# Output-product units inside the last head pairs of a Mamba-2 scan, first loads by token tile, and an expert scatter in rounded parts

### What is the reference?

```
# first block, layer 0: Mamba-2 mixer
zxbcdt = u @ w_in                       # z (2048), xbc (4096), dt (32 heads)
xbc = silu(causal_conv(xbc)); xs, B, C = split(xbc)
dt = softplus(dt_raw + dt_bias)
y = chunked_scan(xs * dt, dt * a, B, C) # 32 heads of 64, groups of 4 heads
y = (y + xs * d_skip) * silu(z)
y = y * rsqrt(mean(y*y over each of 8 groups of 256) + eps) * norm_w
mix = y @ w_out                         # 2048 -> 1024
h = layer_norm(alpha * h + mix)         # then MLP, attention layer, MLP
# second block: modulated norms, attention + delta rule, then the experts
# 4 groups of 8 experts; each token goes to one group, two of its experts
for g in range(4):
    y = y + sum_e comb[:, g, e] * (silu(t @ gate[g,e]) * (t @ up[g,e])) @ down[g,e]
x = x + g2 * y ; out = rms_norm(x)
```

### What was edited?

1. **Start.** SP first loads 128 columns of `const` (the identity), then `h` as two transfers, one for each token tile; the rest of `const` follows after unit 1. Unit 0 is split in two column halves, and the first `half_T` waits for its half alone.
2. **Between in stage and scan.** The `da` products follow `z_half(0, 0)` directly; four groups of xs transposes, `z_half(0, 1)`, the other four, then `z_half(1, 0)`; `z_half(1, 1)` moves behind `running(1)`. ACT and DVE do the splits of units 20 and 21 later, behind the first decay arguments.
3. **Scan's end.** The out stage's order of units becomes 0, 4, 1, 5, 2, 6, 3, 7. Units 0 and 4 are done as four tiles, one behind `head_y` of each of the pairs 12 to 15. Splits of places 28 and 29 stand in pairs 13 and 15, those of 30 and 31 among the last norm steps.
4. **Scatter.** `group_y` is made in two halves and split into `group_y_hi` and `group_y_lo`; the scatter matrix is fp32r, and each float32 product becomes two fp32r products. The halves move to steps n = 3 and 5.

```diff
+         "out": [("out", n) for n in (0, 4, 1, 5, 2, 6, 3, 7)],
+OUT_BANKS = ((1, 7), (2, 3))
+X_BANKS = (4, 0, 2, 3)
@@ SP
-            sp.dma_start(h[:, :, :], x.rearrange("(t p) d -> p t d", p=P)).then_inc(S["x_in"], 16)
-            sp.dma_start(const[:, :], consts).then_inc(S["x_in"], 16)
+            sp.dma_start(const[:, 0:P], consts[:, 0:P]).then_inc(S["x_in0"], 16)
+            sp.dma_start(h[:, 0, :], x[0:P, :]).then_inc(S["x_in0"], 16)
+            sp.dma_start(h[:, 1, :], x[P:T, :]).then_inc(S["x_in1"], 16)
...
-                if u == 0:
+                if u == 1:
+                    sp.dma_start(const[:, P:], consts[:, P:]).then_inc(S["const_in"], 16)
                     sp.dma_start(col[:, :], cols).then_inc(S["const_in"], 16)
@@ ACT
-            for j in range(AHEAD):
+            act.wait_ge(raw_ready[0], 16)
+            for c in range(2):
+                A(unit_half(hi[0], c), unit_half(raw[0], c), ACT.Copy).then_inc(S[("first_hi", "w_hi_done")[c]], 1)
+            for j in range(1, AHEAD):
                 split(j)
...
-            z_read(0)
             act.wait_ge(S["small_mm"], 1 + 1)
             A(csT_hi[:, :], PS[0:32, 6, 0:T], ACT.Copy).then_inc(S["csT_done"], 1)
-            z_read(1)
+            z_read(0)
...
+                if hp == 0:
+                    z_read(1)
...
+                if hp in (13, 15):
+                    split(at("out") + hp // 2 - 6 + AHEAD)
...
-            for g in range(4, GROUPS):
-                y_high(g)
+            y_high(4)
+            y_high(5)
+            split(at("out") + 2 + AHEAD)
+            y_high(6)
+            y_high(7)
+            split(at("out") + 3 + AHEAD)
...
+                def y_high(g):
+                    for c in range(2):
+                        act.wait_ge(S["yg_sb"], 2 * g + c + 1)
+                        A(ygh[:, 512 * c:512 * c + 512], yg[:, 512 * c:512 * c + 512], ACT.Copy).then_inc(S["yg_hi"], 1)
@@ PE
             z_half(0, 0)
-            z_half(0, 1)
...
-            z_half(1, 0)
-            z_half(1, 1)
-            pe.wait_ge(S["small_read"], 2)
...
+            for n in range(4):
+                x_rows(n)
+            z_half(0, 1)
+            for n in range(4, 8):
+                x_rows(n)
+            z_half(1, 0)
+            pe.wait_ge(S["small_read"], 2)
             pe.wait_ge(S["x_read"], 8)
...
             running(0)
             running(1)
+            z_half(1, 1)
...
+            def out_early(i):
+
+                pe.wait_ge(*((S["z_done"], 7 + i) if i < 2 else (S["d_read"], PAIRS - 3 + i)))
+                last = out_tile(4 * (i // 2), i % 2)
+                if i % 2:
+                    last.then_inc(S["unit_done"], 1)
...
                 head_y(hp)
+                if hp >= 12:
+                    out_early(hp - 12)
...
             group_sums(GROUPS - 2)
-            pe.wait_ge(S["cb_read"], GROUPS)
-            pe.wait_ge(S["z_done"], 8)
-            out_unit(0)
+            out_unit(1)
             group_scale(GROUPS - 2)
             group_sums(GROUPS - 1)
-            out_unit(1)
+            out_unit(5)
             group_scale(GROUPS - 1)
-            for n in range(2, 6):
-                out_unit(n)
-            last_two(lambda n, t: out_tile(6 + n, t))
+            out_unit(2)
+            out_unit(6)
+            last_two(lambda n, t: out_tile(3 + 4 * n, t))
...
                     for c in range(2):
-                        last = mm(PS[:, 5 + c, :], scatter[:, g, t * P:(t + 1) * P], yg[:, 512 * c:512 * c + 512],
-                                  start=True, stop=True)
+                        pe.wait_ge(S["yg_lo"], 2 * g + c + 1)
+                        for n, part in enumerate((ygh, ygl)):
+                            last = mm(PS[:, 5 + c, :], scatter[:, g, t * P:(t + 1) * P],
+                                      part[:, 512 * c:512 * c + 512], start=n == 0, stop=n == 1)
...
-                    if nt == 1 and g and n in (2, 3):
-                        scatter_half(g - 1, n - 2)
+                    if nt == 1 and g and n in (3, 5):
+                        scatter_half(g - 1, n // 2 - 1)
@@ DVE
-            split(at("in", 16) + AHEAD)
...
-            split(at("in", 17) + AHEAD)
...
             decay_arg(1)
+            split(at("in", 16) + AHEAD)
             for hp in range(PAIRS):
...
+                if hp == 0:
+                    split(at("in", 17) + AHEAD)
...
+                if hp in (13, 15):
+                    split(at("out") + hp // 2 - 6 + AHEAD)
...
+            y_low(5)
+            split(at("out") + 2 + AHEAD)
+            y_norm(6)
...
-                    tt(yg[:, :].rearrange("p (c n) -> p c n", c=2), PS[:, 3:5, :],
-                       mod[:, 5, :].rearrange("p (c n) -> p c n", c=2), ALU.mult).then_inc(S["yg_sb"], 1)
+                    for c, s in halves():
+                        tt(yg[:, s], PS[:, 3 + c, :], mod[:, 5, s], ALU.mult).then_inc(S["yg_sb"], 1)
+
+                def y_low(g):
+                    for c, s in halves():
+                        dve.wait_ge(S["yg_hi"], 2 * g + c + 1)
+                        tt(ygl[:, s], yg[:, s], ygh[:, s].bitcast(F32), ALU.subtract).then_inc(S["yg_lo"], 1)
```

More of the change, by code:

```diff
@@ L83 @@
 MLP_ORDER += [30, 31]
-STAGE = {"vkq": [("v", 0), ("v", 1), ("v", 2), ("k", 0), ("q", 0), ("v", 3)] + [(n, k) for k in range(1, 4) for n in ("k", "q")],
+STAGE = {"out": [("out", n) for n in (0, 4, 1, 5, 2, 6, 3, 7)],
+         "vkq": [("v", 0), ("v", 1), ("v", 2), ("k", 0), ("q", 0), ("v", 3)] + [(n, k) for k in range(1, 4) for n in ("k", "q")],
          "o": [("o", n) for n in (0, 2, 1, 3)],
@@ L302, in build @@
         gather = mem("gather", 160, [P, 4, TT, P])
-        scatter = mem("scatter", 164, [P, 4, T])
+        scatter = mem("scatter", 164, [P, 4, T], F32R)
         slots = mem("slot_numbers", 181, [P, P])
@@ L506, in mod_read @@
                       ).then_inc(S["mod_read"], 1)
-            plain_splits("out", 7)
+            for i in range(4, 7):
+                split(at("out") + i + AHEAD)
             tile_high(1, 0, 0)
@@ L512, in _ @@
             rows_high(0, 0)
-            plain_splits("out", 1, 7)
+            split(at("out") + 7 + AHEAD)
             mlp(0)
@@ L755, in moe @@
                         group_high(g + 1, n // 2 - 2)
+                    if nt == 1 and g and n == 1:
+                        y_high(g - 1)
                     if e >= 1:
                         split(down_at(e - 1) + AHEAD)
+                if nt == 1:
+                    y_high(3)
             group_high(0, 0, 7)
@@ L786, in half_T @@
             def half_T(u, c, xT, out):
-                w = split_unit(u, KD)
+                if u == 0 and c == 0:
+                    pe.wait_ge(S["first_lo"], 1)
+                    w = [t[0][:, :].rearrange("p (k f) -> p k f", k=KD) for t in (hi, lo)]
+                else:
+                    w = split_unit(u, KD)
                 for k in range(KD):
@@ L886, in _, with x_rows @@
             mm(PS[0:32, 6, P:T], da[:, 1, :], triu, start=False, stop=True).then_inc(S["small_mm"], 1)
-            z_half(1, 0)
-            z_half(1, 1)
-            pe.wait_ge(S["small_read"], 2)
-            pe.wait_ge(S["silu_done"], 16)
-            for n in range(8):
+            def x_rows(n):
                 wait(pe, S["x_read"], n - 3)
@@ L896, in _ @@
                 for c in range(4):
-                    last = pe.transpose(tr_bank(n, (4, 5, 6, 0)[n % 4])[:, c, :], xbcT[:, k + c, t * P:(t + 1) * P], ident)
+                    last = pe.transpose(tr_bank(n, X_BANKS[n % 4])[:, c, :], xbcT[:, k + c, t * P:(t + 1) * P], ident)
                 last.then_inc(S["xtr_done"], 1)
+            pe.wait_ge(S["silu_done"], 16)
+            for n in range(4):
[5 more added lines that the diff above has]
+            pe.wait_ge(S["small_read"], 2)
             pe.wait_ge(S["x_read"], 8)
@@ L941, in group_scale, with out_tile, out_unit @@
                 last.then_inc(S["ms_wide"], 1)
+            yT = [lambda k: yTh[:, k % 2, k // 2, :], lambda k: yTl[:, k, :]]
+            def out_tile(n, t):
+                pe.wait_ge(S["ylo"], 4 * (n % 4) + 4)
+                return tile_N(at("out", n), t, yT, 4 * (n % 4), 4, [[PS[:, b, :] for b in OUT_BANKS[n // 4]]],
+                              n % 4 == 0, n % 4 == 3)
+            def out_unit(n):
+                for t in range(TT):
+                    last = out_tile(n, t)
+                last.then_inc(S["unit_done"], 1)
[3 more added lines that the diff above has]
+                if i % 2:
+                    last.then_inc(S["unit_done"], 1)
             scores(0)
@@ L1520, in _ @@
             to_T(0)
-            for j in range(AHEAD):
+            for c in range(2):
+                dve.wait_ge(S[("first_hi", "w_hi_done")[c]], 1)
+                tt(unit_half(lo[0], c), unit_half(raw[0], c), unit_half(hi[0], c).bitcast(F32), ALU.subtract
+                   ).then_inc(S[("first_lo", "w_lo_done")[c]], 1)
+            for j in range(1, AHEAD):
```

(27 more changed lines are left out.)

23 lines of the change are left out of this document (8 added, 15 removed).

### What did one profiled run look like?

How to read it: one execution, slowest core, us unless ns; L and a number is a source line. 1 busy time by engine, 2 the same in 40 slices (tenths; PEclk the granted TensorE clock), 3 DMA queues, 4 the chain that set the end, 5 groups by cost and what they waited for, 6 DMA issues and landing times.

```text
span 1448.9 us, 19190 instructions
## 1 busy us (share of the span) xinstructions
PE 1358.1 (94%) x8108; PEld 1181.6 (82%) x8108; DVE 995.8 (69%) x1109; ACT 741.0 (51%) x767; POOL 164.8 (11%) x183
## 2 busy tenths in 40 slices
PE   6998998999999988899999899998999899999996
PEld 6997887799998787689999698788877787887874
DVE  6886563767878655467765745647566688888884
ACT  6654672344443477544444355723324476676662
POOL 0000452010000025310000100015200000000000
PEclk9998996999999999999999989999999999999999
DMA  7552222557877433256775353321253499898982
GB/s 293 193 185 88 88 88 106 185 206 288 310 292 286 157 117 116 88 213 258 288 259 178 115 197 136 102 88 59 64 199 131 163 356 347 318 356 318 353 340 91
DMA packets 41465, 290.30 MB, mean 200 GB/s; under 512 B 4605, under 2 KB 4885, under 8 KB 7328
## 3 DMA queue, kind: packets, MB, share of 16 engines
q1 hardware_dynamic: 35408, 252.76, 47.3%
q0 software_dynamic: 5968, 36.27, 6.7%
HBM read 286.90 MB, written 2.11 MB: 199 GB/s over the span
## 4 chain that ended last, share of the span: by engine, by line
PE 80%; DVE 11%; ACT 4%; POOL 2%; issue 1%; DMA 1%; POOLq 0%; DVEq 0%; SPq 0%; ACTq 0%
PE banks L777 23%; PE banks L779 22%; PE banks L778 22%; DVE w_lo L1492 2%; PE banks L1294 2%; PE banks L1383 1%; ACT w_hi L368 1%; PE banks L1427 1%; POOL neg_log L2233 1%; DVE conv L1832 1%; PE banks L1084 1%; PE banks L922 1%; ACT L554 1%; DVE pre_norm L1637 1%; POOL tiny L2210 1%
## 5 line engine op out<-in xcount | busy, mean ns | idle before, releaser
L1492 DVE TENSOR_TENSOR w_lo<-raw,w_hi 128x2048 fp32r<-128x2048 f32 x238 | 547.1, 2309 | 146.6 <-ACT w_hi L368 144.9
L368 ACT ACTIVATE w_hi<-raw 128x2048 fp32r<-128x2048 f32 x238 | 450.9, 1908 | 21.7 <-DMA raw<-weights 21.6
L777 PE MATMUL banks<-hT_hi,w_hi 128*128 128x256 f32 x1120 | 324.6, 290 | 4.9 <-DVE w_lo L1492 4.9
L778 PE MATMUL banks<-hT_lo,w_hi 128*128 128x256 f32 x1120 | 320.4, 286 | 0.0
L779 PE MATMUL banks<-hT_hi,w_lo 128*128 128x256 f32 x1120 | 320.4, 286 | 0.0
L777 PEld LDWEIGHTS banks<-hT_hi,w_hi 128*128 128x128 f32 x1120 | 218.8, 195 | 10.7 <-issue 7.8
L778 PEld LDWEIGHTS banks<-hT_lo,w_hi 128*128 128x128 f32 x1120 | 218.7, 195 | 1.3
L779 PEld LDWEIGHTS banks<-hT_hi,w_lo 128*128 128x128 f32 x1120 | 218.4, 195 | 0.0
L777 PE MATMUL banks<-w_hi,hT_hi 128*128 128x512 f32 (+1 forms) x240 | 92.4, 385 | 14.4 <-DVE hT_lo L1498 9.0
L777 PE MATMUL banks<-w_hi,act_hi 128*128 128x512 f32 x256 | 100.1, 391 | 0.4 <-DVE act_lo L1693 0.4
L777 PE MATMUL banks<-w_hi,group_T_hi 128*128 128x512 f32 x248 | 99.3, 400 | 0.7 <-ACT scatter L743 0.7
(11 more groups left out here) (399 smaller groups left out, 2243.3 us busy)
## 6 DMA issues: line engine op xcount, KB each, us to landing
raw<-weights SPq DMA_DIRECT2D x238, 1024.0 KB, 4.8
mod_raw<-weights POOLq DMA_DIRECT2D x24, 1024.0 KB, 5.1
ln_gain_bias<-ln_rows POOLq DMA_DIRECT2D x4, 1024.0 KB, 7.0
h<-x SPq DMA_DIRECT2D x1, 1024.0 KB, 5.0
h<-x POOLq DMA_DIRECT2D x1, 1024.0 KB, 5.5
rms_gain<-rms_rows POOLq DMA_DIRECT2D x2, 512.0 KB, 6.3
h_rows<-h POOLq DMA_DIRECT2D x1, 1024.0 KB, 4.4
bias_rows<-bias_table POOLq DMA_DIRECT2D x1, 1024.0 KB, 11.9
```

What stands on the lines that cost most here:

```text
L368: A(hi[u % RING][:, :], raw[u % RING][:, :], ACT.Copy).then_inc(S["w_hi_done"], 1)
L777: mm(out, a[0], b[0], start=start, stop=False)
L778: mm(out, a[0], b[1], start=False, stop=False)
L1492: tt(lo[u % RING][:, :], raw[u % RING][:, :], hi[u % RING][:, :].bitcast(F32), ALU.subtract).then_inc(S["w_lo_done"], 1)
```

### How fast was the old version?

| what | us |
|---|---|
| time, median of 3 runs | 1455.3 (1453.62 to 1455.91) |
| the profiled execution's own time | 1450.81 |
| its span | 1448.9 |
| TensorE busy in it | 1358.1 |
| VectorE busy | 995.8 |
| ScalarE busy | 741.0 |

### What did the forecast say?

TensorE was taken as the bound, busy 1358.1 of 1448.9 us. Terms 4.3 + 10.3 + 7.3 + 4.9 + 0.4 = 27.2 us, off the 1455.3 median, gave 1428.1 us; range 1423 to 1439.

### What happened to the run time?

Faster: a run takes 1.7% less time than it did.

The changed kernel takes 1430.0 us (median of 4 runs, 1424.96 to 1432.23) against 1455.6 beside it: a ratio of 0.983 with a 95% interval of 0.9814 to 0.9847, or 25.6 us less where 27.2 were forecast (1428.1). A second series of six runs later gave 0.9845 (0.981 to 0.988), some 22.5 us less. The profiled execution took 1432.23 us. The kernel before runs near 1451 in some executions and near 1455.5 in others; all four of the first comparison (1453.6 to 1455.9) lay in the upper part, its profiled execution (1450.8) in the lower.

The account below looks back on a forecast made before the run.

Parts of the forecast that it names:

- The start: Before the first product: with loads reordered and unit 0 halved it comes at 11.3, not 15.64; -4.3 us.
- The passage: From in stage to scan: da's products and transposes between z halves bring head_y(0) to 138.4 from 148.72; -10.3 us.
- The rule that spoke against it: Trainium skill, at the passage's transposes: they don't count as TensorE being busy, so half clock returns; two drops leave -6.9.
- The scan's end: Out tiles in the last head pairs and new unit order: end at 276 against 283.3, two clock falls charged; -7.3 us.
- TensorE at 20 of 20 from 115 to 205: Sign to look for in the windows from 115 to 205 us: TensorE busy for 20 of 20.
- The scatter: Expert stage: four fp32r products take 0.91 us, 0.81 less for each of six halves inside the groups; -4.9 us.
- the end: Last group of the scatter: second half takes 1.1 us, not 1.96; -0.4 us, bounds -0.9 to +0.4.
- All other stages keep their order: Stages outside the four places of the change: order kept, no gain or loss counted.
- The norm chain: Rival: splits in the scan's last pairs delay the norm chain, so part 3 gives nothing; 1435.4 us, chance 0.09.
- the weight stream: Rival: the weight stream holds the experts, so part 4 gives nothing; 1433 us, chance 0.11.
- The rival of a clock that falls more often: Rival: more clock falls around the transposes and between tiles, 3.4 + 3.8 less gain; 1435.3 us, chance 0.16.
- Its reading that what fell had idle time before it: TensorE's clock in the trace: where it fell, 2.5 or 3.67 idle us stood behind it; small work elsewhere ran at full clock.

Follow-up runs that it names:

- run 5: Changed kernel with each of the first 16 transposes of x made four times, 48 transposes more; 1436.4 us in one run.
- runs 6 to 8: Changed kernel with VectorE's y_low earlier, 1423.4 us; with units 1, 5 and 2 tile by tile between small products, 1425.9; with both edits, 1422.5.
- the parts alone: Kernel before with only one of the change's four parts each: start 1447.2 us, passage 1443.7, scan's end 1448.5, scatter 1450.3.
- run 12: Changed kernel with the third product left out of the experts' down products, 128 fewer, output less exact; 1416.4 us, ratio 0.9741.
- part 4: Kernel before with only the scatter changed to two rounded parts, four fp32r products for two fp32 ones in each half; 1450.3 us, ratio 0.9969.
- run 9: The changed kernel once more, nothing altered; 1430.5 us over 6 runs, ratio 0.9845.
- tile_early: Changed kernel with VectorE's y_low moved ahead of the rounding and the mean square of its head pair; 1423.4 us, ratio 0.9808.
- small_spread2: Changed kernel with both new orders at the scan's end, w_small products dealt out by threes, and the wait ahead of da's products covered; 1416.4 us, ratio 0.975.

### Why was the prediction right, point by point?

- **The start, -4.3 forecast, -4.08 measured** (-3.8 alone). The first transpose waited for h until 4.96, 0.3 longer than the 4.65 worked out from bytes ahead of it; ACT's and DVE's first halves cost what was put down (1.00 and 1.18 each). Nothing was given back in the 15 units behind.
- **The passage, -10.3 forecast, -10.05 measured.** Each step of the chain held, da's products behind one z half, x's reads hidden, head_y(0) behind two z halves, and the clock stayed full over da and the transposes, shown by itself in run 5. The rule that spoke against it did not apply.
- **The scan's end, -7.3 forecast, -7.12 measured.** First tile near 199 forecast, 199.49 measured; eight of its twelve products ran slow, as put down; the three waits behind pair 15 are there too (1.14, 1.06, 1.06), with the two falls of the clock that were charged. The early tile ended at 203.9 and the sums of group 6 at 222.9, 14.0 and 14.1 us ahead of the 217.9 and 237.0 of the old time; head_y(0) was 14.15 ahead, so the sum held step by step to 0.2 us. The mechanism, that a wait brings the clock down and the products behind it pay, is shown by runs 6 to 8. One sign was put down wrong: "TensorE at 20 of 20 from 115 to 205" leaves no room for the wait ahead of the first tile that the same part charges, and that came (2.34 us).
- **The scatter, -4.9 forecast, -4.6 measured** (-4.9 alone); the end -0.4 forecast, +0.2 measured, inside its bound of +0.4: the last half did run at half clock, behind 1.31 us of waiting.
- **Sum 27.2, at the points 25.7.** The 1.5 us are the four small errors (0.2, 0.25, 0.2, 0.3) and the end (0.6). The mechanism of every term is borne out. That the medians gave 25.6 is luck, as said above: the second series gave some 22.5, and the two profiled executions 18.6.
- **A term put at nothing.** "All other stages keep their order" is so, but the stretch between the layer norm and the experts took 7.1 us more in the profile of after. What the trace shows there is a lower clock, whose level differs between executions of one code too; whether the change has a part in it is open.
- **Rivals.** The norm chain was not held up and the weight stream did not bind, both shown by the parts alone; run 12 shows that the latter was a fair rival. The rival of a clock that falls more often did not come true where it was placed: around the transposes and between the tiles the clock fell where forecast. In the middle stretch it did stand lower, 0.97 against 0.98 on the mean.
- **What the prediction did not see:** the half clock at 110 us. Its reading that what fell had idle time before it was incomplete in the trace of before already, where the clock fell at 114.7 with none. The fall is in both kernels and so has no effect on the difference where it is equally long, though it can add 4 to 5 us to one execution of either. The kernel before ran either near 1451 or near 1455.5, a step of the same size; that the two lengths of this stretch make it is argued from the profiles (head_y(0) at 148.7 in a run of 1450.8, and at 153.4 in one of part 4) and not shown, as the other runs have no profile. The twelve runs of part 4 fit it: three at 1445.6 to 1446.8, seven at 1450.2 to 1452.4, the profiled one with its long form among these.

### What carries over to other kernels?

Cost a wait of TensorE with what follows it: here 2.3 us of waiting took 4.0, because the products behind it ran at half clock. The cures were an operand made ready earlier and dense work of the right size (one tile of 2.7 us) put into each gap; closing the first gap alone gave 2.5 us, the later ones alone 5.7, all of them 10.7. Read the granted clock also where an engine looks perfectly busy: a block of products with few columns is such a place, and dealing it out among dense ones kept the clock up. And compare two profiles stage by stage: a stretch of the same instructions differed by 7 us between executions of one code, more than most of the parts here are worth.

### What did the runs show of the hardware?

- **The clock falls without idle time.** 48 back-to-back products of 32 columns (5.3 us) were in twelve profiles of twelve accompanied or followed by half clock, with TensorE never idle (6.00 of 6.00 us in the changed kernel); 64 transposes of 128 columns in 7.2 us were not. With the small products dealt out by threes the fall was gone in two profiles of two.
- **How long it stays down varies** between executions of the same code: 3.4 us in the changed kernel and in run 9, 10.2 in run 12, whose code is the same up to there. In twelve profiles the length goes with where the fall began: at the block's end or behind it (110.8 us in the changed kernel) eight times short, inside it (108.9 in tile_early) four times long.
- **VectorE beside GpSimd.** The rounding of a unit took 3.78 us instead of 2.29 where it started 0.2 us behind POOL's decay product, as these rows of the changed kernel show; it cost nothing here. In nine of the ten profiles in which the pair starts 0.2 us apart it took 3.78 or 3.79 and 5.67 to 5.69; in small_spread2 it took 2.27 and 5.97, so which of them pays is open.

```profile
130.04 3.78 DVE L1542 TENSOR_TENSOR w_lo<-raw,w_hi 128x2048 fp32r<-128x2048 f32 x1
...
129.84 5.68 POOL L2258 TENSOR_TENSOR decay<-decay,cb 128x768 f32<-128x768 f32 x2 [129.01 <-ACT decay L460]
```

- **The weight stream** reached 365 GB/s over 50 us when TensorE asked for more, against 339 to 349 over 240 us where TensorE was the bound (the kernel before, the changed one, part 4 alone). The Trainium skill (DMA: Bandwidth & Descriptors, Specifications) gives about 358 for a core; this single core went 2% above it.
